# Full-row products in a blocked triangular inverse, interleaved turns, and another order of output tiles

## The edit

In the projections of the three attention layers the last step of tiles 0 to 2 is now issued before the last four of tile 3 (before: all but the last of tile 3, then the last of each). In the delta-rule layer's projection the last two steps over the inner dimension are taken tile by tile. ScalarE splits the next weights of tiles 0 to 3 ahead of its copy and square of the tile (projections with a norm by squares only, not the feed-forward ones). In the inverse, the products of the last two levels read all 96 rows and no longer 32 or 64; the rows that they now read beside the block are zero, for which GpSimd clears the buffers of x for two levels more, and VectorE waits for it. Eight of 30 filler products move ahead of the wait for the last head's matrix. Only four of the eight first turns stand ahead of the doubling; the others are issued between the first products, whose wait is for the block inverses, and VectorE spreads the last three blocks between its copies.

```diff
--- before.py
+++ after.py
@@ -586,9 +586,10 @@
             part(2, 4, last)
             pe_outputs(pe, f, PAIRS - 1)
             pe.wait_ge(gate_ready, g)
-            part(3, 0, last)
-            for j in range(4):
+            part(3, 0, 4)
+            for j in range(3):
                 part(j, last, KT)
+            part(3, 4, KT)
             add(0)
             part(4, 0, KT)
             add(1)
@@ -673,12 +674,15 @@
                 dst = bank[4 + r if "down" in wname else j % 4]
                 if KIND[wname] == "down":
                     split(j)
+                refill_first = KIND[wname] != "down" and j < 4
+                if refill_first:
+                    split(j)
                 act.wait_ge(chunk_used, out_tile_done(wname, j))
                 nc.scalar.activation(m[:, j, c0:c1], dst[:, c0:c1], ACT.Copy).then_inc(m_ready, 1)
                 n = j + sq0[norm]
                 wait(act, sq_used, n - 1)
                 nc.scalar.activation(sq[:, r, c0:c1], dst[:, c0:c1], ACT.Square).then_inc(sq_ready, 1)
-                if KIND[wname] != "down":
+                if KIND[wname] != "down" and not refill_first:
                     split(j)
             tile(0, 0)
             tile(1, 1)
@@ -1509,7 +1513,8 @@
                 if h:
                     compact(h - 1)
             pe.wait_ge(dn["kt_out"], NC * DNH)
-
+            pe.wait_ge(dn["qn"], DNH)
+            keep_clock(8)
             pe.wait_ge(dn["at"], DNH)
             pe.wait_ge(dn["qk"], DNH)
             compact(DNH - 1)
@@ -1518,32 +1523,37 @@
             for k in range(BASE - 1, 0, -1):
                 nc.tensor.matmul(bank[ROW_BANK[k - 1]][0:C, 0:DNH * NC * k], row_from[:, (k - 1) * C:k * C],
                                  by_block(low)[:, :, 0:k], start=True, stop=True).then_inc(dn["rows8"], 1)
-            keep_clock(30, 3)
+            keep_clock(22, 3)
 
             def x_of(n):
-                pe.wait_ge(dn["d_in"], n - DNH + 1)
+                if n < 2 * DNH:
+                    pe.wait_ge(dn["d"], n - DNH + 1)
+                else:
+                    pe.wait_ge(dn["d_in"], n - DNH + 1)
                 wait(pe, dn["x_out"], n - DNH - 1)
                 part = part_of(n)
                 for c in range(NC):
                     cc = slice(c * C, (c + 1) * C)
                     if part:
                         lo, hi = part
-                        mm = nc.tensor.matmul(sub(bank[n % 2][hi], c, lo), sub(a_tr[lo, n % DNH, :], c, hi),
-                                              sub(d_in[lo, n % DNH, :], c, lo), start=True, stop=True)
+                        mm = nc.tensor.matmul(sub(bank[n % 2][hi], c, lo), sub(a_tr[:, n % DNH, :], c, hi),
+                                              sub(d_in[:, n % DNH, :], c, lo), start=True, stop=True)
                     else:
                         mm = nc.tensor.matmul(bank[n % 2][0:C, cc], a_tr[:, n % DNH, cc], d_in[:, n % DNH, cc], start=True, stop=True)
                 mm.then_inc(dn["x"], 1)
 
             def update(n):
                 pe.wait_ge(dn["x_out"], n - DNH + 1)
-                pe.wait_ge(dn["d"], n - 1)
+                pe.wait_ge(dn["d_in"], min(n - DNH + 1, DNH))
+                if n >= DNH + 2:
+                    pe.wait_ge(dn["d"], n - 1)
                 part = part_of(n)
                 for c in range(NC):
                     cc = slice(c * C, (c + 1) * C)
                     if part:
                         lo, hi = part
-                        mm = nc.tensor.matmul(sub(bank[2 + n % 2][lo], c, hi), sub(x_slot(n)[hi], c, lo),
-                                              sub(d_tr[hi, n % DNH, :], c, hi), start=True, stop=True)
+                        mm = nc.tensor.matmul(sub(bank[2 + n % 2][lo], c, hi), sub(x_slot(n), c, lo),
+                                              sub(d_tr[:, n % DNH, :], c, hi), start=True, stop=True)
                     else:
                         mm = nc.tensor.matmul(bank[2 + n % 2][0:C, cc], x_slot(n)[:, cc], d_tr[:, n % DNH, cc], start=True, stop=True)
                 mm.then_inc(dn["dd"], 1)
@@ -1556,14 +1566,17 @@
                     src = d_in if n < DNH else d_tr
                     mm = nc.tensor.transpose(bank[4 + n % 2][0:C, cc], src[:, n % DNH, cc], ident[0:C, 0:C])
                 mm.then_inc(dn["t"], 1)
-            for n in range(LEVELS * DNH + 4):
-                if DNH <= n < LEVELS * DNH:
+            for n in range(TURN_FIRST):
+                turn(n)
+            for n in range(DNH, LEVELS * DNH + 4):
+                if n < LEVELS * DNH:
                     x_of(n)
                 if DNH <= n - 2 < LEVELS * DNH:
                     update(n - 2)
-                back = n - (0 if n < DNH else 3)
-                if n < DNH or DNH <= back < (LEVELS - 1) * DNH:
-                    turn(back)
+                if TURN_FIRST + n - DNH < DNH:
+                    turn(TURN_FIRST + n - DNH)
+                if DNH <= n - 3 < (LEVELS - 1) * DNH:
+                    turn(n - 3)
                 if turn_at(n) is not None:
                     turn_values(turn_at(n))
 
@@ -1633,10 +1646,13 @@
             pe.wait_ge(dn["oinv"], 1)
             for hd in range(DNH):
                 spread_o(hd)
-            for k in range(KT):
+            for k in range(KT - 2):
                 pe.wait_ge(dn["olo"], k + 1)
                 for j in range(4):
                     out_part(pe, "w_dn_out", "post2", o_op, TAIL, None, False, j, [k])
+            pe.wait_ge(dn["olo"], KT)
+            for j in range(4):
+                out_part(pe, "w_dn_out", "post2", o_op, TAIL, None, False, j, [KT - 2, KT - 1])
 
             def add(j):
                 out_add(pe, "w_dn_out", "post2", TAIL, False, j)
@@ -1948,15 +1964,17 @@
                 st.settle()
                 st(nc.vector.tensor_tensor(inv3[:, :, 0:k], inv3[:, :, 0:k], part3[:, :, 0:k], ALU.subtract))
                 st.settle()
-            for n in range(DNH):
+            def expand(n):
                 full = d_in[:, n, :].rearrange("p (c b t) -> p c b t", c=NC, t=BASE)
                 own = inv3[:, n * NC:(n + 1) * NC, :].unsqueeze(2).to_broadcast([C, NC, C // BASE, BASE])
                 blocks_of = tb("own_block").unsqueeze(1).unsqueeze(3).to_broadcast([C, NC, C // BASE, BASE])
                 nc.vector.tensor_tensor(full, own, blocks_of, ALU.mult).then_inc(dn["d"], 1)
+            for n in range(TURN_FIRST + 1):
+                expand(n)
             for n in range(DNH, LEVELS * DNH + 2):
                 if n < LEVELS * DNH:
                     lv = n // DNH
-                    dve.wait_ge(dn["clear"], min(lv, LEVELS - 3))
+                    dve.wait_ge(dn["clear"], lv)
                     wait(dve, dn["dd"], n - DNH - 1)
                     dve.wait_ge(dn["x"], n - DNH + 1)
                     masks = tb("levels")[:, (lv - 1) * C:lv * C].unsqueeze(1).to_broadcast([C, NC, C]) if lv < LEVELS - 2 else None
@@ -1966,6 +1984,8 @@
                     else:
                         nc.vector.tensor_tensor(lower(by_chunk(x_slot(n)), lv), lower(by_chunk(bank[n % 2][0:C, 0:TP]), lv),
                                                 lower(masks, lv), ALU.mult).then_inc(dn["x_out"], 1)
+                if TURN_FIRST + 1 + n - DNH < DNH:
+                    expand(TURN_FIRST + 1 + n - DNH)
                 if n - DNH in SPLIT_AT:
                     split_lo(dve, "w_dn_out", 0, 2 + SPLIT_AT.index(n - DNH))
                 if n > DNH + 1:
@@ -2041,6 +2061,8 @@
         def by_chunk(ap):
             return ap.rearrange("p (c t) -> p c t", c=NC)
 
+        TURN_FIRST = 4
+
         def x_slot(n):
             return x_st[:, n // DNH % 2 * 2 + n % 2, :]
 
@@ -2068,8 +2090,10 @@
                 blocks_of = tb("own_block").unsqueeze(1).unsqueeze(3).to_broadcast([C, NC, C // BASE, BASE])
                 nc.gpsimd.tensor_tensor(x_st[:, n % 4, :].rearrange(split, c=NC, t=BASE), a_tr[:, n, :].rearrange(split, c=NC, t=BASE),
                                         blocks_of, ALU.mult).then_inc(dn["pair"], 1)
-            for lv in range(1, LEVELS - 2):
+            for lv in range(1, LEVELS):
                 pool.wait_ge(dn["block"], DNH)
+                if lv >= 3:
+                    pool.wait_ge(dn["dd"], (lv - 2) * DNH)
                 half = lv % 2 * 2
                 nc.gpsimd.memset(x_st[:, half:half + 2, :], 0.0).then_inc(dn["clear"], 1)
```

## The program it belongs to

```python
def gated_deltanet(h, w_in, conv_w, a_log, dt_bias, o_gain, w_out):
    ...
    kk = jnp.einsum('bhnid,bhnjd->bhnij', kc, kc)
    A = jnp.where(strict, kk * dec * bc[..., :, None], 0.0)
    lhs = A + jnp.eye(C, dtype=jnp.float32)
    rhs = jnp.concatenate([kc * (bc * jnp.exp(gc))[..., None], vc * bc[..., None]], axis=-1)
    sol = lax.linalg.triangular_solve(lhs, rhs, left_side=True, lower=True, unit_diagonal=True)
    ...
    _, O = lax.scan(step, S0, (to_n(W), to_n(U0), to_n(qk), to_n(q_dec), to_n(k_dec), to_n(g_last)))
    ...
    return (O.reshape(B, Lp, DN_HD).astype(h.dtype) @ w_out)[:, pad:]

def forgetting_attention(h, w_in, b_forget, q_gain, k_gain, w_out):
    ...
    return (o @ w_out)[:, pad:]
```

## The kernel as it stood

| | |
|---|---|
| median of 3 runs | 1240.11 us (1237.98 to 1241.96) |
| the profiled execution | 1245.05 us, its span 1243.3 us, mean granted clock 0.971 |
| TensorE products busy | 1183.2 us (95%) |
| VectorE busy | 854.2 us (69%) |
| ScalarE busy | 707.2 us (57%) |
| GpSimd busy | 58.2 us (5%) |
| one step of an output projection (three products) | 0.38 us |
| output projection of the first layer, tiles 0 to 7 | about 180 to 205 us |
| delta-rule layer: last preparation, row-by-row inverse | 572 to 584 us |
| its turns and doubling | 584 to 628 us |
| its scan | 628 to 662 us |
| its output projection | from 668.5 us |

### Profiler output for the unedited kernel

The page is one execution under the profiler, slowest core; times in us unless marked ns, Lnnn a source line. Parts: engine busy times, 40 slices in busy tenths (PEclk is TensorE's granted clock), DMA queues, the critical chain, the costliest instruction groups (busy, mean ns, idle before and its releaser), DMA issues.

```text
span 1243.3 us, 27522 instructions
## 1 busy us (share of the span) xinstructions
PE 1183.2 (95%) x10101; PEld 1112.5 (89%) x10101; DVE 854.2 (69%) x1673; ACT 707.2 (57%) x1465; POOL 58.2 (5%) x64
## 2 busy tenths in 40 slices
PE   5999998999999999998998899999999999999996
PEld 4888887999999889988897799999988998899995
DVE  4888875777764487876434677875457876778874
ACT  6776755566654468664334566665545665555543
POOL 0000000122100000001000011110000000000000
PEclk9999998999999999998969899999999999999998
DMA  7333324355555444530100446556635443444431
GB/s 249 128 118 119 101 85 136 97 173 169 173 167 165 118 148 155 173 120 2 35 1 2 136 136 186 184 162 187 194 98 154 123 135 119 136 153 135 135 119 35
DMA packets 50087, 160.35 MB, mean 129 GB/s; under 512 B 5504, under 2 KB 8448, under 8 KB 49888
## 3 DMA queue, kind: packets, MB, share of 16 engines
q1 hardware_dynamic: 50016, 159.37, 41.3%
HBM read 158.30 MB, written 1.05 MB: 128 GB/s over the span
## 4 chain that ended last, share of the span: by engine, by line
PE 88%; DVE 5%; ACT 4%; issue 1%; DMA 1%; SPq 0%; POOL 0%; ACTq 0%; DVEq 0%
PE banks L378 24%; PE banks L380 22%; PE banks L379 22%; PE banks L500 2%; PE banks L917 2%; ACT w_hi L359 2%; PE banks L453 1%; PE banks L897 1%; DVE w_lo L364 1%; PE banks L882 1%; DVE m L533 1%; PE banks L1557 1%; PE banks L879 1%; PE banks L1602 1%; PE banks L1485 1%
## 5 line engine op out<-in xcount | busy, mean ns | idle before, releaser
L364 DVE TENSOR_TENSOR w_lo<-raw,w_hi 128x1024 fp32r<-128x1024 f32 (+5 forms) x332 | 370.2, 1121 | 194.1 <-ACT w_hi L359 193.0
L378 PE MATMUL banks<-x_hi,w_hi 128*128 128x272 f32 (+2 forms) x1624 | 477.7, 294 | 7.1 <-DVE x_lo L513 3.4
L379 PE MATMUL banks<-x_lo,w_hi 128*128 128x272 f32 (+2 forms) x1624 | 464.6, 286 | 0.0
L380 PE MATMUL banks<-x_hi,w_lo 128*128 128x272 f32 (+2 forms) x1624 | 464.4, 286 | 0.0
L359 ACT ACTIVATE w_hi<-raw 128x1024 fp32r<-128x1024 f32 (+5 forms) x332 | 314.5, 955 | 93.0 <-PE banks L380 87.1
L378 PEld LDWEIGHTS banks<-x_hi,w_hi 128*128 128x128 f32 x1624 | 307.4, 189 | 19.1 <-issue 9.1
L379 PEld LDWEIGHTS banks<-x_lo,w_hi 128*128 128x128 f32 x1624 | 308.4, 190 | 0.1
L380 PEld LDWEIGHTS banks<-x_hi,w_lo 128*128 128x128 f32 x1624 | 307.7, 189 | 0.0
L378 PE MATMUL banks<-hid_hi,w_hi 128*128 128x272 f32 (+1 forms) x352 | 101.3, 288 | 0.0
L380 PE MATMUL banks<-hid_hi,w_lo 128*128 128x272 f32 (+1 forms) x352 | 99.8, 284 | 0.0
L379 PE MATMUL banks<-hid_lo,w_hi 128*128 128x272 f32 (+1 forms) x352 | 99.8, 284 | 0.0
(11 more groups left out here) (303 smaller groups left out, 1770.2 us busy)
## 6 DMA issues: line engine op xcount, KB each, us to landing
raw<-w_up SPq DMA_DIRECT2D x88, 512.0 KB, 4.1
raw<-w_attn SPq DMA_DIRECT2D x32, 512.0 KB, 4.1
raw<-w_dn SPq DMA_DIRECT2D x32, 512.0 KB, 4.1
raw<-w_moba SPq DMA_DIRECT2D x32, 512.0 KB, 3.9
raw<-w_down SPq DMA_DIRECT2D x32, 384.0 KB, 3.2
raw<-w_down SPq DMA_DIRECT2D x32, 320.0 KB, 3.2
raw<-w_mla SPq DMA_DIRECT2D x16, 384.0 KB, 3.4
raw<-w_attn_out SPq DMA_DIRECT2D x8, 512.0 KB, 3.9
```

Of the source, the lines that this page charges most:

```text
L364: nc.vector.tensor_tensor(w_lo[:, q, 0:wd], raw[:, q, 0:wd], w_hi[:, q, 0:wd].bitcast(F32), ALU.subtract).then_inc(lo_done, 1)
L378: nc.tensor.matmul(dst, hi, src[0][:, k, c0:c1], start=first, stop=False)
L379: nc.tensor.matmul(dst, hi, src[1][:, k, c0:c1], start=False, stop=False)
L380: return nc.tensor.matmul(dst, lo, src[0][:, k, c0:c1], start=False, stop=last)
```

## Forecast, written ahead of the run

The prediction took the product for the weights on TensorE, busy 95% of the span, as the bound. Its likeliest sum was 1240.1 - 5.3 - 2 - 10 = 1223 us, range 1217 to 1235.

## On the chip

New time over old: 0.9881, so faster.

The changed kernel took 1225.12 us as the median of 4 executions (1225.04 to 1228.09), the kernel before 1241.03 beside it: ratio 0.9881, 95% interval 0.9856 to 0.9906. The ten executions of the changed kernel together have a median of 1228.7 us, the 47 of the kernel before that ran beside it and beside its variants, one of 1240.0. The change is worth 10 to 16 us, and the second value is the better founded one: it has 6 and 11 executions, the first has 4 and 4.

What follows compares the result with a forecast made beforehand.

Steps and rivals of the forecast that it cites:

- The output projections: Four output projections: earlier tile 0 and early refill save about 1.6, 1.5, 1.1 and 1.1 us, together 5.3 us.
- The clock in the scan: From 624 to about 648 us: with 96 rows the clock holds, little better than even chance, saving 10 us.
- Full rows in themselves: Last levels of the doubling: lost overlap of neighbouring small products against saved switching of row groups, put at zero.
- The start: Start of the doubling: eight fillers moved earlier take 1.6 us off, four hidden turns about 1 us; together 2 us.
- The case that did come about: Fourth level and scan: the clock falls despite 96 rows, and the kernel takes about 1233 us.
- The rival in which the clock falls sooner and stays low longer than before: Clock falls at third level's start, low 15 us more, costing 7.5 us; with later refill stall 1244 us; slower 0.02.

Runs made afterwards that it cites:

- the second value: The unedited changed kernel measured again, against the kernel before: 1230.18 us against 1239.92, ratio 0.9919 (0.9903 to 0.9935).

## Looking back

### Why the prediction came out in the range, and which of its steps missed

The main cause of the measured gain is the removed refill wait in the four output projections. With the new order of output tiles and the early refill alone the kernel took 1234.4 us against 1239.8, 5.4 us less; with that part alone taken out of the changed kernel it took 1236.2 us, 6.0 more than the changed kernel's 1230.2. The second cause is the use of all 96 rows in the last two levels of the doubling, through a shorter stretch at half clock: 2.6 us alone by the medians, 1.5 by the ratio (interval -4.5 to +1.6 us, so not shown by its times alone), 3.7 us when taken out, and 4.1 us in the stretch of the traces in which it acts. The changed start of the doubling (fillers and turns) is worth 0 to 1 us. The three values by taking out, 6.0 + 3.7 + 0.9 = 10.6 us, account for the 9.7 us that the second measurement of the whole gave. The first two of them compare kernels of different measurements; against the kernel before of the same measurement they are 4.8 and 4.7 us, so that the new tile order is worth more than the rows rests on the runs of each part alone and on the traces (5.4 against 4.1 us). The first measurement's 15.9 us held some 5 us more than the second. Its four executions had higher mean clocks (0.981 to 0.984) than five of the six later ones (0.974 or 0.975 in four of them), but at the same mean clock of 0.981 they were still 3.4 us faster; where that comes from stays open.

| part | predicted | alone | taken out of the changed kernel |
|---|---|---|---|
| order of output tiles, early refill | -5.3 us | -5.4 us | 6.0 us slower |
| start of the doubling | -2 us | +0.4 us | 0.9 us slower |
| all rows, products themselves | 0 | 0.78 against 0.77 us a head | not told apart |
| all rows, through the clock | -10 us | -2.6 us | 3.7 us slower |
| sum | -17.3 us | | measured -15.9, then -9.7 us |

**The output projections: right, in mechanism and size.** The step was that tile 0 ends three steps of 0.38 us sooner and that the refill's 1.07 + 1.24 us no longer stand behind a copy and a square. Where no clock fell in it, the first projection takes 33.4 us in the traces with this part and 35.1 in one without it: 1.6 us, as predicted. The delta-rule layer's takes 30.25 against 31.83, with a fall in both: 1.6 us, predicted 1.5. The third and the fourth, which have the new order alone, take 1.1 us less each, as predicted: each had a wait of 1.1 us for the refill before and has none after. One reading that I made from the two traces after the prediction went too far: I put 3.2 and 3.1 us on the first two projections, taking the half clock in them (190.6 to 194.1 and 668.5 to 671.9 us) for an effect of the waits. In the delta-rule layer it cannot be one, as it is over 10 us before the wait there (682.0 to 683.7 us); with the new tile order alone, and the wait gone, the clock fell at the same place, with the first product of the projection. In the first projection the wait is not enough to make the clock fall: with full rows alone, where the wait of 1.7 us is in place, the clock stayed at 1.00. These are the two stretches in the kernel before, then the same place with full rows alone:

```profile
190.00:194.00 4.00, 4.00 (x21) 4.00 (x22) 2.45 (x2) 1.81 (x5) 0.00 (x0) 0.58 0.70 203
668.00:672.00 4.00, 3.54 (x16) 3.54 (x17) 4.00 (x13) 2.33 (x6) 0.00 (x0) 0.57 0.00 0
...
186.00:190.00 4.00, 2.37 (x19) 2.40 (x20) 3.15 (x3) 3.56 (x8) 0.00 (x0) 1.00 0.30 78
190.00:194.00 4.00, 4.00 (x45) 3.75 (x45) 1.75 (x2) 2.80 (x5) 0.00 (x0) 1.00 0.85 307
```

Whether that wait makes a fall likelier is not shown: the clock fell right behind it in two of the four traces that have it, and at that place in none of the six that do not.

**The clock in the scan: the step that missed.** I forecast, at a little better than even chance, that with 96 rows the clock would hold and that the 24 us at half clock would give back 10 us. It fell in every trace. What the rows did was to shorten the stretch at half clock:

| kernel | rows in the last levels | half clock, from - to | its length | last levels and scan |
|---|---|---|---|---|
| before | 32, 64 | 624.1 - 648.0 us | 23.9 us | 53.0 us |
| new tile order alone | 32, 64 | 618.8 - 642.7 | 23.9 | 53.0 |
| new start alone | 32, 64 | 618.4 - 645.7 | 27.3 | 54.6 |
| changed, old rows | 32, 64 | 611.7 - 635.6 | 23.9 | 52.6 |
| full rows alone | 96 | 620.2 - 637.2 | 17.1 | 49.3 |
| changed | 96 | 618.6 - 635.7 | 17.1 | 50.3 |
| changed, second trace | 96 | 618.2 - 635.3 | 17.1 | 49.8 |
| changed, old tile order | 96 | 622.5 - 639.5 | 17.1 | 50.1 |
| changed, no early fillers | 96 | 616.8 - 630.5 | 13.7 | 48.4 |
| changed, old start | 96 | 621.5 - 631.7 | 10.2 | 47.5 |

The four kernels with the old rows have 52.6 to 54.6 us, mean 53.3, the six with full rows 47.5 to 50.3, mean 49.2. These groups do not overlap, so the 4.1 us between them are shown; the forecast of 10 was two and a half times too large. The price of a microsecond at half clock was not the error: 10 of 24 us was assumed, 0.42 us of time for each, and the traces give 4.1 us of time for 9.4 us less at half clock (24.8 us on average with the old rows, 15.4 with full rows), 0.44 for each. The error was that all of the stretch would go, when a little over a third of it went. That it is the number of rows in use that does this, and not the clears of the buffers that came with it, was not separated; GpSimd's clears took 0.57 us each and the list of waits names nobody who waited for the two new ones. The Trainium skill, page "TensorE: Matmul & The Clock Gate", section "What's actually happening", says that the throttled state is the default and that activity releases it. The traces bear out the two levels; but TensorE was busy 20.39 of 21 us from 626 to 647 us in the kernel before, mostly in the scan, and the clock stayed at 0.50 all that time.

**Full rows in themselves: zero, as predicted, but not for the reason given.** I set a lost overlap of small products against saved switching between row groups. No run shows a cost of that switching, and there was no lost overlap: with 96 rows the x product and the update still run at the same time, as the timeline of the changed kernel shows (start, length, line, out<-in, shapes).

```profile
604.16 0.20 PE L1539 MATMUL banks<-d_in,a_tr 96*32 96x32 f32 x1
604.19 0.20 PE L1555 MATMUL banks<-d_tr,x_st 96*32 96x32 f32 x1
604.20 0.20 PE L1539 MATMUL banks<-d_in,a_tr 96*32 96x32 f32 x1
604.22 0.20 PE L1555 MATMUL banks<-d_tr,x_st 96*32 96x32 f32 x1
```

They start 0.01 to 0.03 us apart. The twelve of one x and one update are through in 0.39 us (604.05 to 604.44), and in the kernel before, with 32 rows, in 0.39 us too (612.63 to 613.02). Six x products by themselves took 0.30 us (600.32 to 600.63), so the six of an update cost 0.09 us more beside them. One head of the third level takes 0.78 us, before 0.77. The Trainium skill, page "TensorE: Matmul & The Clock Gate", section "Part 3: Packing small matmuls — row/col tiling", says that matmuls in different tiles of the array can run at the same time; the trace agrees for two that share all 96 rows and differ in their 32 columns.

**The start: right where it acts, not found in the whole.** Predicted were 2 us, from eight fillers that move into an earlier wait and four turns that hide behind first products. The stretch from the first row product to the third level is 2.0 us shorter when the clock falls in the row-by-row inverse (31.1 against 33.1 us) and 3.9 when it holds (29.2). The prediction took the 5.90 us of the fillers as they stood, most of them at half clock (576.4 to 583.2 us); with the clock at 1.00 VectorE's inverse sets the time, and from the first row product to the first x it is 6.9 us with 22 fillers behind the row products and with 30. In the whole the gain is not found: the start alone gave +0.4 us, and taking it out cost 0.9. In both pairs of traces the last levels and the scan took back 1.5 and 2.3 us, through a longer stretch at half clock. That this giving back belongs to the start and not to the moment at which a single execution was looked at is not shown, since it rests on two pairs of single traces; the times show only that the gain did not arrive. The early fillers did not decide the clock there: it fell at 574 us with them and held to past 577 us without them. Whether the new start makes a fall there rarer is not shown: the clock fell in two of five traces with all of it, and in all four with the old start.

**The total.** 1223 us was predicted, 1217 to 1235 as the range; the two medians, 1225.1 and 1230.2, lie inside. That the first one is only 2 us off is luck: the clock term was -10 us where about -4 was measured, and that measurement came out 5 us below the later one. The case that did come about, the clock falling all the same, had been put at about 1233 us, 3 us above the second median. The rival in which the clock falls sooner and stays low longer than before, 1244 us, did not come about.

### What to carry to other kernels

A wait in which an engine refills a buffer can be taken at its length: order the work so that the freed buffer is free first, put the refill ahead of the copies that wait for the same event (this was not run apart from the new order), and count the steps moved; that forecast was right to some tenths of a microsecond in each of four places. A stretch at half clock near a wait is no evidence that the wait made it: look whether it starts ahead of the wait, and compare it with an execution or a variant in which the wait is there and the clock holds. Where a kernel's clock differs from one execution to the next, take more executions, and run each part alone and each part taken out, before a gain of one per cent is shared out among parts.

### What the runs showed of the hardware

- The granted clock differs between executions of one kernel. In 43 executions of the kernel before its mean went from 0.969 to 0.979 and the time from 1236.1 to 1245.0 us. The ten with a mean of 0.972 or less took 1243.1 us on average, the seventeen with 0.976 or more 1239.1. Each microsecond at half clock went with about 0.3 us of time over the whole kernel, and with 0.44 us in the last levels and the scan, where TensorE hardly waits.
- A busy TensorE can stay at 0.50 for long: 24 us from the fourth level into the scan of the kernel before, 10 to 17 us with all rows in the last levels, and it came back to 1.00 within the same kind of work.
- In six of the ten traces the clock fell within 0.3 us of the first product of the delta-rule layer's projection, for 3.4 us, whether or not the refill wait some 13 us later was there. In the 6 us before, TensorE had been busy for 4.35 us in the kernel before.
- Products that use the same 96 rows, but other columns of the array and other banks, started 0.01 to 0.03 us apart: twelve of two kinds took 0.39 us where six of one kind took 0.30, with 96 rows, and twelve took the same 0.39 us with 32 rows.
